# Wider gate/up loads from expert 6 on, and a count that stands behind the first gather

## The diff under test

`WIDE` begins with expert 6 instead of expert 16, so the gate/up units of experts 6 to 15 are loaded in pairs of 4 MB too. As the planner gives pairs to them, the slots of most later units change as well. The three counting products stand behind `gather_first(0)`; the wait for the second copy of the rows (`xn_copied, TT`) that stood ahead of them is gone, the wait for all three stays.

```diff
-        WIDE = range(16, E - 1)
+        WIDE = range(6, E - 1)
...
-            pe.wait_ge(xn_copied, TT)
-            for s, (_, m) in enumerate(tiles):
-                ins = mm(ps[0:1, COUNT_BANK, 0:E], ones[0:m, 0:1], memb[0:m, s, :], s == 0, s == NT - 1)
-            ins.then_inc(rank_done, 1)
-
             pe.wait_ge(xn_copied, NT)
...
             gather_first(0)
+            for s, (_, m) in enumerate(tiles):
+                ins = mm(ps[0:1, COUNT_BANK, 0:E], ones[0:m, 0:1], memb[0:m, s, :], s == 0, s == NT - 1)
+            ins.then_inc(rank_done, 1)
             for e in range(E):
```

## The computation

```python
logits = (xt @ w_router + b_router)
top_v, top_i = lax.top_k(logits, TOP_K)
gates = jax.nn.softmax(top_v, axis=-1)
counts = jnp.bincount(flat_e, length=N_EXPERTS)
...
gu = xblk @ w_gu[e] + b_gu[e]            # (rows, 1024) @ (1024, 2048)
gate, up = jnp.split(gu, 2, axis=-1)
gate = jnp.minimum(gate, SWIGLU_LIMIT)
up = jnp.clip(up, -SWIGLU_LIMIT, SWIGLU_LIMIT)
hid = (up + 1.0) * (gate * jax.nn.sigmoid(gate * SWIGLU_ALPHA))
y = hid @ w_dn[e] + b_dn[e]              # (rows, 1024) @ (1024, 1024)
```

## Baseline

| | us |
|---|---|
| median of 3 runs | 1174.85 |
| lowest and highest | 1174.79, 1176.46 |
| the profiled execution | 1177.47 |
| its span in the profile | 1175.5 |
| TensorE busy (matmul) | 1113.1 |
| VectorE, ScalarE busy | 309.2, 185.6 |
| read from HBM | 432.35 MB, 372 GB/s over the span |
| loads of w_gu: 4 MB, 2 MB | 30, 68 |

### One profiled run, no edit

How to read it: one execution, slowest core, us unless ns; L and a number is a source line. 1 busy time by engine, 2 the same in 40 slices (tenths; PEclk the granted TensorE clock), 3 DMA queues, 4 the chain that set the end, 5 groups by cost and what they waited for, 6 DMA issues and landing times.

```text
span 1175.5 us, 12276 instructions
## 1 busy us (share of the span) xinstructions
PE 1113.1 (95%) x5262; PEld 546.3 (46%) x5263; DVE 309.2 (26%) x599; ACT 185.6 (16%) x329; POOL 20.3 (2%) x46
## 2 busy tenths in 40 slices
PE   9999999999999999999998889999989999989997
PEld 7777676444444443333333334443434343433356
DVE  3156742312221231112111211121112111211135
ACT  3151151111111111111110111111111111101133
POOL 4001000000000000000000000000000000000000
PEclk9999999999999999999999999999999999999999
DMA  9463589999999999999999999999999999999941
GB/s 240 125 172 86 150 278 429 383 418 414 428 420 430 428 427 427 427 428 428 427 428 432 430 429 432 429 433 428 429 428 429 431 428 430 431 430 425 423 169 42
DMA packets 78000, 437.92 MB, mean 373 GB/s; under 512 B 6316, under 2 KB 54712, under 8 KB 56952
## 3 DMA queue, kind: packets, MB, share of 16 engines
q1 hardware_dynamic: 74224, 434.01, 90.1%
q10 hardware_dynamic: 3304, 2.55, 0.7%
q0 software_dynamic: 416, 0.54, 0.2%
HBM read 432.35 MB, written 4.72 MB: 372 GB/s over the span
## 4 chain that ended last, share of the span: by engine, by line
PE 57%; DMA 40%; DVE 1%; ACT 1%; issue 0%; ACTq 0%; POOL 0%; DVEq 0%; POOLq 0%
PE ps L1060 55%; DMA ring<-in_w_gu 28%; DMA ring<-in_w_dn 7%; DMA late_pair<-in_w_dn 2%; DMA ring<-in_w_ple_gate 2%; PE ps L1523 1%; DVE ring L1878 0%; DVE acc L1757 0%; PE ps L1081 0%; PE ps L1560 0%; PE ps L1358 0%; PE ps L1685 0%; DVE tok L1760 0%; PE ps L1174 0%; ACT tok L793 0%
## 5 line engine op out<-in xcount | busy, mean ns | idle before, releaser
L1060 PE MATMUL ps<-ring,aT 128*64 128x512 f32 x976 | 216.9, 598 | 13.3 <-DMA ring<-in_w_gu 11.9
L1060 PE MATMUL ps<-ring,s 128*64 128x512 f32 x912 | 207.0, 607 | 15.5 <-DMA ring<-in_w_gu 15.5
L1060 PE MATMUL ps<-ring,wst 128*64 128x512 f32 x768 | 172.6, 595 | 15.4 <-DMA ring<-in_w_dn 15.3
L2067 DVE TENSOR_SCALAR wst<-ps 128x512 f32<-128x512 f32 x32 | 22.1, 692 | 459.4 <-PE ps L1060 459.4
L1060 PEld LDWEIGHTS ps<-ring,aT 128*64 128x64 f32 x976 | 69.3, 137 | 148.7 <-issue 128.0
L1060 PEld LDWEIGHTS ps<-ring,s 128*64 128x64 f32 x912 | 64.2, 139 | 146.7 <-issue 121.1
L1060 PEld LDWEIGHTS ps<-ring,wst 128*64 128x64 f32 x768 | 55.1, 137 | 125.1 <-issue 112.2
L1060 PE MATMUL ps<-aT,wst 128*128 128x288 f32 x384 | 97.6, 410 | 0.0
L957 ACT ACTIVATE wst<-wst 128x512 f32<-128x512 f32 x32 | 20.2, 630 | 472.5 <-DVE wst L2067 472.5
L1060 PE MATMUL ps<-sel,tok 128*128 128x256 f32 (+1 forms) x432 | 93.4, 358 | 0.0
L1060 PEld LDWEIGHTS ps<-aT,wst 128*128 128x128 f32 x384 | 71.6, 190 | 21.6 <-issue 1.2
(11 more groups left out here) (273 smaller groups left out, 705.5 us busy)
## 6 DMA issues: line engine op xcount, KB each, us to landing
ring<-in_w_gu SPq DMA_DIRECT2D x30, 4096.0 KB, 21.9
ring<-in_w_gu SPq DMA_DIRECT2D x58, 2048.0 KB, 22.7
ring<-in_w_dn SPq DMA_DIRECT2D x47, 2048.0 KB, 26.7
late_pair<-in_w_dn SPq DMA_DIRECT2D x15, 2048.0 KB, 26.9
late_pair<-in_w_gu SPq DMA_DIRECT2D x9, 2048.0 KB, 18.0
wst<-in_w_in SPq DMA_DIRECT2D x28, 512.0 KB, 4.0
ring<-in_w_ple_gate SPq DMA_DIRECT2D x4, 1024.0 KB, 26.5
ring<-in_state_hgrn SPq DMA_DIRECT2D x4, 512.0 KB, 6.0
```

Of the source, the lines that this page charges most:

```text
L1060: return pe.matmul(o, lhsT, rhs, start=start, stop=stop, skip_group_check=True)
L2067: dve.tensor_scalar(gbuf, ps[:, gu_bank(e, 0), :], SWIGLU_LIMIT, None, ALU.min).then_inc(gate_ready, 1)
```

## On the chip

The kernel now needs 0.65% more time.

| | before | after |
|---|---|---|
| median, us (6 runs each) | 1175.05 | 1183.61 |
| lowest and highest | 1174.54, 1176.46 | 1182.99, 1183.91 |
| profiled execution | 1177.47 | 1183.62 |
| span | 1175.5 | 1181.6 |

The ratio is 1.0065, with a 95% interval from 1.0055 to 1.0076: the change makes the kernel slower, by 8.6 us between the medians and by 6.15 between the two profiled executions. The ratio's 0.0065 is 7.6 us of 1175 (6.5 to 8.9), a little under the distance of the medians. The forecast was 1181.4 with a range of 1179.0 to 1184.0; the measured median is 0.4 us under the upper end.

A forecast was written before the change was run, and what follows sets the result against it. TensorE bounds until about 440 us, then SP's load stream, whose end sets the kernel's end. A pause of +8.0 us (moved count's 0.35 included) less 1.5 of pace gives +6.5, so 1181.4 us, range 1179.0 to 1184.0.

The forecast's parts named there:

- The stream of loads sets the end, and a pause in it is paid in full: SP's queue runs without a pause from some 317 us to 1134.63 us; any earlier pause is paid in full there.
- The pause opens at unit 34 only: Expert 6's first pair: queue dry at 347.3 us, next load at 353.4, stream 8.0 us later; no second gap.
- Just in time: Expert 6's second pair on SP lands at 374.9 us and TensorE wants it at 376.0.
- The cost of meeting an empty queue, 2.4 us: A load on SP's empty queue takes 2.4 us beyond the pace, up to 0.8 us more for 4 MB.
- recurs a few times in the run: Late landing in SP's stream, as at 392.8 us instead of 391.4; if the gap absorbed one, 1.5 us less.
- The pace, 0.08 us a pair: A 4 MB load on SP takes 9.71 us against 9.79 for two of 2 MB; 19 pairs give 1.5 us back.
- The count, 0.35 us: Counting products moved behind the first gather: gather and first gate/up product on TensorE start 0.35 us earlier, bounds 0 and 0.42.
- The sum: Whole kernel: +8.0 - 1.5 = +6.5 us, 1184.0 us in a profile and 1181.4 us for the median.
- No gap: Rival: SP's queue still holds an unlanded load when the first 4 MB is issued; 1.9 us gained, 1172.9 us; chance 0.08.
- A second gap: Rival: SP's queue dries again at expert 8's first pair, or the first gap is longer; 4 us more, 1185.4; chance 0.06.
- No pace from 4 MB: Rival: 4 MB loads on SP are no faster, only the gap remains; +8.0 us, 1182.9 us; chance 0.04.
- A fixed cost for each load: Rival: 20 fewer loads on SP each save 2.4 us, 48 us gained against 8 lost; 1135 us; chance 0.03.

The follow-up runs named there:

- late34: Kernel before, with the load of unit 34 (first of expert 6) waiting for 31 finished units instead of 28; 1187.02 us, ratio 1.0088.
- late88: Kernel before, with the load of unit 88 (expert 15) waiting for three finished units more; 1176.45 us, ratio 1.0001.
- wide6_only: Kernel before, with 4 MB loads from expert 6 on, the counting products left ahead of the gather; 1184.22 us, ratio to before 1.0071.
- count_only: Kernel after, with 4 MB loads only from expert 16 again, so only the counting products are moved; 1175.75 us, ratio to before 1.0002.
- before_again: Kernel before, unchanged, run and profiled a second time; 1175.91 us, ratio 1.0007.
- two_narrow_pair_wait: Kernel after, with experts 6 to 15 loaded 2 MB at a time, both loads behind the wait for the pair's later slot; 1186.15 us, ratio to before 1.0092.
- wide9: Kernel after, with 4 MB loads from expert 9 on instead of 6; 1175.19 us, ratio to before 0.9993; measured again 1174.88 us, 0.9985.
- wide7: Kernel after, with 4 MB loads from expert 7 on instead of 6; 1176.21 us, ratio to before 1.0000.
- two_narrow_own_wait: As two_narrow_pair_wait, but each 2 MB load of experts 6 to 15 waits for its own slot alone; 1180.68 us, ratio to before 1.0035.

## Looking back

### Why the prediction was right, and what in it was off

- **The stream of loads sets the end, and a pause in it is paid in full.** Right. late34 and late88 show it both ways.
- **The pause opens at unit 34 only.** Right: the stream dry at 347.1 (said: 347.3), issue at 352.55 (353.1), one dip in the rates, no second one. TensorE's first waits for a load are at 375.7 and 395.3 us and small, the first one that matters at 405.0. "Just in time" for the second pair was 0.3 us too friendly, since it landed at 375.7 and not at 374.9. The 466 us given for today's first wait was a misreading: that wait is for a down load (the 438.94 + 27.32 of the earlier trace rows); the first for a gate/up load is at 515.3.
- **The cost of meeting an empty queue, 2.4 us.** This term was mis-sized: it is 2.3 to 2.4 us beyond the pace for the first 2 MB, and about 1.4 us more came in the 2 MB behind them. A 4 MB load holds both. It took 13.4 us from issue to landing where 12.1 was reckoned, so 3.7 us instead of 2.4, past the 0.8 us that were allowed for. The 2.4 us is not the time from issue to start, as the prediction has it: in after the first piece begins 0.96 us after the issue and in late34 0.97; in late34 the first piece of most of the 16 parts then takes 1.0 to 1.5 us instead of 0.61. The trace of before had it: the loads of 222.33 and 225.76 us, behind a short pause of the stream, landed 7.2 and 10.1 us after their issue, that is 6.4 us apart. I had taken such landings for noise ("recurs a few times in the run").
- **The pace, 0.08 us a pair.** Right in kind: from the landing of unit 35 to the end 774.7 and 774.8 us with 4 MB loads (after, wide6_only), 775.9 to 776.1 with 2 MB loads (count_only, before_again, two_narrow_pair_wait). 1.3 us instead of 1.5.
- **The count, 0.35 us.** Right on TensorE (4.24 us to 3.88); no ratio can tell it from nothing.
- **The sum.** Between the profiles it was +6.15 us against a forecast of +6.5, but that nearness is partly luck: the first profile of before holds the extra late landing at 392.8 us, which makes its stream some 0.8 us longer, and after's front ran 0.5 us earlier before the change has any part in it (SP's issue of the eighth unit stood at 200.24 us in before and 199.73 in after). In the stream alone the forecast was 8.0 + 0.35 - 1.5 = 6.9 us, and 919.2 against the mean of before_again and count_only (911.6) is 7.6: 1.3 more for the start behind the pause, 0.2 for the pace, and 0.8 less because the unbroken stream of those two runs had landed unit 35 some 0.8 us later after the issue of unit 10 (135.5 and 135.8 us) than in the first profile (134.8), so that the pause delayed it by less. The median was 2.2 us above the forecast; 0.7 of it is this. The rest is not assigned: single profiles lie up to 2.4 us from their kernel's median (the first of before +2.4, wide6_only +1.5, late34 -2.0), and the medians of before differ by 1.2 us between the measurements (1175.05 to 1176.21).
- **The rivals.** *No gap* is what wide9 shows, three experts on: 1.0 to 1.2 us faster, for 1.5 forecast. *A second gap* did not come. *No pace from 4 MB* fell with the landings above. *A fixed cost for each load* fell too: 20 loads fewer gave 1.3 us, not 40 or 48. Into an empty queue 2 MB took 7.2 to 7.3 us from issue to landing, and in a full one the landings are 4.9 us apart. The Trainium skill's about 2.0 us fixed beside the bytes (DMA: Bandwidth & Descriptors, Anatomy of one DMA), fitted on another queue than SP's, makes 6.8 us for 2 MB, an estimate: near the first, and not to be seen in the second.

### What to carry to other kernels

When one queue of transfers sets the end, look for the place where it holds the least work, and keep every coarser wait (two slots instead of one, a larger load) away from there. The measure is the stock: the time from an issue to the landing of all that was issued before it. Here three units more, some 16 us later on SP, cost 10 us at a stock of 9.6 us (347.3 less 337.75, before) and nothing at one of 25.7. The engine that seems to be the bound at that place does not show the loss; it comes out hundreds of microseconds later. A change that is right in the steady part should begin where the stock is more than what the new wait adds, with a few us to spare: with 3.8 us left at the issue 0.7 us were still lost at the start (wide7), with 9.6 (late88) and 10.8 (wide9) nothing.

One thing was not tried. The planner gives the down units 38 and 39, which stand behind expert 6's pairs on SP, slots 1 and 6, free after 28 and 30 units; in before those counts came at 337.75 and 349.98 us. Issued ahead of the pairs, they would have given the stream work during the pause.

### What the hardware showed beyond that

- A pause of the stream costs more than its length. The first 2 MB behind it take 2.3 to 2.4 us more than the pace, and the 2 MB behind them about 1.4 us more: 6.2 to 6.4 us between two landings in two_narrow_pair_wait, two_narrow_own_wait and late34, and in before at 229.5 and 235.9 us.
- In every trace single landings are late in a full stream too, by 0.6 to 1.6 us, and mostly 235 to 245 us apart: in after near 611, 846 and 1082 us, in before near 393, 624, 860 and 1105, in before_again near 565, 810 and 1046. So the places differ between two profiles of one kernel. The last one of after stands in the chain above: the load of 1058.15 us lands at 1081.54, 30.56 us behind the landing at 1050.98, where the expert before took 29.21. One more or less of them moves a single profile by more than the moved count does.
- The traces have a likely cause for both, which no run puts to the test. The DMA view names beside SP's queue (q1) two queues for instructions; its rows give packets, MB and share of the 16 engines. First late34 from 360 to 366 us, then before from 386.5 to 392.86 us, where a load landed 1.5 us late:

```profile
q1 hardware_dynamic: 170, 2.52, 99.3%
q8 instruction: 1, 0.02, 1.0%
q14 instruction: 1, 0.01, 0.3%
```

```profile
q1 hardware_dynamic: 179, 2.67, 99.0%
q8 instruction: 1, 0.02, 1.1%
```

A 16 KB packet of q8 comes about every 29.5 us, and eight of them make 235 us. From 340 us on, every landing of the 14 traces that is late by 0.9 us or more, other than by a pause, follows one of them by 2 to 11 us. And only single parts of the load are late. In before the last two of the 16 parts landed at 386.44 and 386.50 us, those of the next load at 391.40 and 392.86: one part took 6.4 us, the others the usual 4.9. Behind the pause of late34 the 16 parts of the first load landed within 0.4 us of each other, and in the next load two of them stand out by 0.8 and 1.4 us. In before the same two instruction packets came at 361.2 and 363.1 us, but the parts were 2.8 us apart already, the delayed part was not the last, and no landing was late. So the 1.4 us may be what an instruction packet costs one part, seen at once when a pause has levelled the parts, and otherwise only when it meets the last one.

The mean granted clock of TensorE was 0.985 in after and 0.992 in before; these are means over the span, not shares of it at full clock. The number of waits does not account for it: from 400 to 500 us it was 0.97 in after (busy 92.27 us, longest wait 2.6) and 1.00 in late34 (busy 90.65, longest wait 1.3). A cost of it does not show: the stream kept its pace of 29.2 us an expert, and the tail is 40.9 us in both.
